# Normalising attention probabilities in the product that turns them

### What does this kernel compute?

```python
def blocked_attention(q, k, v, scale):
    def one_block(qblk):                       # 128 queries, all 512 keys
        sc = jnp.einsum('bqhgd,bkhd->bhgqk', qblk, k).astype(jnp.float32) * scale
        p = jax.nn.softmax(sc, axis=-1).astype(v.dtype)
        return jnp.einsum('bhgqk,bkhd->bqhgd', p, v)
...
def token_mixer(u, ...):                       # second stack, one call a layer
    ...
    ya = blocked_attention(qa, ka, va, 1.0 / math.sqrt(GQA_HEAD_DIM))      # grouped
    ...
    yb = blocked_attention(qb, kb, vb, 1.0 / math.sqrt(MLA_QK_DIM))        # latent
    gates = jax.nn.sigmoid((gl + b_gate).astype(jnp.float32)).astype(u.dtype)
    g_a, g_b = gates[..., :D_MODEL], gates[..., D_MODEL:]
    merged = g_a * (ya @ w_branch_a) + g_b * (yb @ w_branch_b)
    return merged @ w_o
```

### What was edited?

GpSimd no longer scales the probabilities of a second-mixer unit. It makes, for each unit and side, a 64-column block that has the inverted sum of each row on the diagonal (twice, once for each half of the rows). TensorE's transposition with the identity becomes a matmul in 32-bit numbers, with the probabilities as weights and that block as moving operand, so that the turned piece comes out scaled. The first mixer kind keeps its scaling and its transpositions.

```diff
+        fold = sb("fold", [P, HD])
+        diag = sb("diag", [P, 4, 2, HD])
...
-                                    mm = pe.transpose(bank[TURNED + t][:, at:at + HD], pbuf[rows, g % 4, side, j * P:(j + 1) * P],
-                                                      ident[rows, rows])
+                                    mm = pe.matmul(bank[TURNED + t][:, at:at + HD], pbuf[rows, g % 4, side, j * P:(j + 1) * P],
+                                                   diag[rows, g % 4, side, :], start=True, stop=True, skip_group_check=True)
...
                 pool.wait_ge(sums_inverted, g + 1)
+                if u["rows"]:
+                    if g >= 4:
+                        pool.wait_ge(turned_a, g - 3)
+                        pool.wait_ge(turned_b, g - 3)
+                    pool.tensor_tensor(diag[:, g % 4], fold[:].unsqueeze(1).broadcast_to([P, 2, HD]),
+                                       red[:, g % 4, 8:10].unsqueeze(2).broadcast_to([P, 2, HD]), ALU.mult).then_inc(probs_scaled, 1)
+                    continue
                 p = pbuf[:, g % 4, :, 0:u["keys"]]
...
+            pool.wait_ge(pool_made, 2)
+            pool.tensor_tensor(fold[:], ident[:, 0:HD], ident[:, HD:P], ALU.add).then_inc(fold_made, 1)
+            pool.wait_ge(fold_made, 1)
```

More of the change, by code:

```diff
@@ L322, in build @@
         up_done, rstd2_ready, cn_ready = sem("up_done"), sem("rstd2_ready"), sem("cn_ready")
-        constants_made = sem("constants_made")
+        constants_made, fold_made = sem("constants_made"), sem("fold_made")
         gate_ready, merged, merged_rounded, merged_split = (sem(n) for n in ("gate_ready", "merged", "merged_rounded", "merged_split"))
```

### What did one profiled run look like?

The page is one execution under the profiler, slowest core; times in us unless marked ns, Lnnn a source line. Parts: engine busy times, 40 slices in busy tenths (PEclk is TensorE's granted clock), DMA queues, the critical chain, the costliest instruction groups (busy, mean ns, idle before and its releaser), DMA issues.

```text
span 3399.6 us, 47968 instructions
## 1 busy us (share of the span) xinstructions
PE 3346.7 (98%) x18400; PEld 2744.6 (81%) x18400; DVE 2088.1 (61%) x2983; ACT 1530.3 (45%) x2396; POOL 1998.9 (59%) x2336
## 2 busy tenths in 40 slices
PE   9999999999999999999999999999999999999999
PEld 8888868888888888758888886788788877888887
DVE  5546776554754478886645667326766676238667
ACT  4334454333533354674333537434444556334444
POOL 6555655555665657755565558545655666546654
PEclk9999999999999999999999999999999999999999
DMA  5223303233222412203333220223222210332321
GB/s 175 82 86 118 105 24 124 75 112 112 87 100 87 137 65 93 78 2 96 113 112 112 76 83 20 63 88 124 99 100 92 91 57 14 94 117 85 113 100 62
DMA packets 89269, 303.70 MB, mean 89 GB/s; under 512 B 10449, under 2 KB 15057, under 8 KB 88657
## 3 DMA queue, kind: packets, MB, share of 16 engines
q1 hardware_dynamic: 86928, 298.53, 26.5%
q10 hardware_dynamic: 2112, 2.10, 0.2%
HBM read 296.39 MB, written 2.10 MB: 88 GB/s over the span
## 4 chain that ended last, share of the span: by engine, by line
PE 48%; DVE 7%; issue 1%; POOL 1%; ACT 1%; DMA 0%; DVEq 0%; ACTq 0%; POOLq 0%
PE bank L426 9%; PE bank L428 9%; PE bank L427 9%; PE bank L983 3%; PE bank L985 3%; PE bank L984 3%; DVE red L1347 1%; PE bank L1324 1%; PE scores L1270 1%; PE bank L2442 1%; PE bank L2444 1%; PE bank L2443 1%; PE bank L1289 1%; POOL extra_lo L415 1%; PE bank L657 1%
## 5 line engine op out<-in xcount | busy, mean ns | idle before, releaser
L415 POOL TENSOR_TENSOR w_lo<-w_raw,w_hi 128x256 fp32r<-128x256 f32 x1754 | 1371.7, 816 | 1068.7 <-ACT w_hi L388 819.4
L426 PE MATMUL bank<-xh,w_hi 128*128 128x512 f32 x2544 | 995.6, 391 | 3.9 <-issue 1.5
L428 PE MATMUL bank<-xh,w_lo 128*128 128x512 f32 x2544 | 988.6, 389 | 0.0
L427 PE MATMUL bank<-xl,w_hi 128*128 128x512 f32 x2544 | 988.4, 389 | 0.0
L388 ACT ACTIVATE w_hi<-w_raw 128x1024 fp32r<-128x1024 f32 (+2 forms) x485 | 499.1, 1039 | 696.4 <-DMA w_raw<-in_ffn_up 271.0
L426 PEld LDWEIGHTS bank<-xh,w_hi 128*128 128x128 f32 x2544 | 477.7, 188 | 105.2 <-issue 4.1
L428 PEld LDWEIGHTS bank<-xh,w_lo 128*128 128x128 f32 x2544 | 477.6, 188 | 99.2
L427 PEld LDWEIGHTS bank<-xl,w_hi 128*128 128x128 f32 x2544 | 477.8, 188 | 98.6 <-issue 1.4
L1106 DVE TENSOR_TENSOR y_tok<-y_tok,bank 128x512 f32<-128x512 f32 x232 | 157.4, 684 | 222.6 <-PE bank L985 222.6
L415 POOL TENSOR_TENSOR extra_lo<-extra_raw,w_hi 128x256 fp32r<-128x256 f32 x208 | 187.1, 931 | 138.6 <-ACT w_hi L388 119.1
L1140 DVE TENSOR_TENSOR work<-bank,sqsum 128x512 f32<-128x512 f32 x88 | 60.7, 690 | 268.1 <-PE bank L428 268.1
(11 more groups left out here) (462 smaller groups left out, 6173.6 us busy)
## 6 DMA issues: line engine op xcount, KB each, us to landing
w_raw<-in_ffn_up SPq DMA_DIRECT2D x176, 512.0 KB, 3.6
w_raw<-in_b_ffn_up SPq DMA_DIRECT2D x64, 512.0 KB, 3.6
extra_raw<-in_ffn_down SPq DMA_DIRECT2D x52, 512.0 KB, 4.6
w_raw<-in_b_gates SPq DMA_DIRECT2D x48, 512.0 KB, 3.5
extra_raw<-in_b_ffn_down SPq DMA_DIRECT2D x40, 512.0 KB, 4.6
w_raw<-in_od_in SPq DMA_DIRECT2D x33, 512.0 KB, 3.4
w_raw<-in_b_in SPq DMA_DIRECT2D x24, 512.0 KB, 4.2
w_raw<-in_ffn_down SPq DMA_DIRECT2D x20, 512.0 KB, 3.5
```

What stands on the lines that cost most here:

```text
L415: ins = pool.tensor_tensor(lo_of(g, part), raw_of(g, part), hi_of(g, part).bitcast(F32), ALU.subtract)
L426: pe.matmul(out, wh, hi, start=first, stop=False)
L427: pe.matmul(out, wh, lo, start=False, stop=False)
L428: return pe.matmul(out, wl, hi, start=False, stop=last)
```

### How long did it take before?

| what | us |
|---|---|
| time, median of 3 (3400.68 to 3401.79) | 3401.66 |
| the profiled execution: time | 3401.59 |
| the profiled execution: span | 3399.6 |
| TensorE busy in the span | 3346.7 (98%) |
| VectorE busy | 2088.1 (61%) |
| ScalarE busy | 1530.3 (45%) |
| GpSimd busy | 1998.9 (59%) |
| GpSimd's scaling of probabilities, L1416, all 88 units of both mixer kinds | 151.2 |
| TensorE's transpositions of the second mixer, L1289 | 44.7 |

### What was predicted before the run?

The prediction took TensorE to bound the second mixer: 3401.7 us before, plus 45 us for the longer turning, less 6 us of shorter waits, is 3440 us. Its range was 3416 to 3466 us in eight cases of ten.

### Faster or slower?

The edit cost 1.9% of the run time.

The changed kernel takes 3466.53 us (median of 4, 3465.93 to 3467.09) against 3401.72 us before: 64.8 us more, a ratio of 1.019 (95% interval 1.0177 to 1.0202).

What follows compares the result with a forecast made beforehand.

Steps and rivals of the forecast that it cites:

- TensorE is the limit in the second mixer's attention: Second mixer, grouped half: TensorE bounds the time, with nothing idle between a unit's transpositions, value products and next scores.
- A 32-bit product is issued twice, so sixteen transpositions become 32 matmuls: Turning of a unit on TensorE: sixteen new products should be 32 matmuls and 32 weight loads.
- The time of one of the 32: Turning on TensorE: a unit taken at 1.34 us, 0.70 us more, so 45 us in 64 units.
- its upper bound: Turning of a unit: 1.7 us if load and product run after each other, some 53 ns each.
- The relief of GpSimd lies almost wholly off the path: Second mixer: GpSimd's scaling is nearly always early; shorter TensorE waits give back 3 us a layer, 6 us in all.
- The sum: Whole kernel: 3401.7 us plus 45 us for the turning less 6 us of waits is 3440 us.

### Why was the prediction wrong in size and right in direction?

The prediction said slower, 3440 us, from 3416 to 3466 us. The measured time is 3466.53 us: half a microsecond outside the range, and 64.8 us over before where 38 us were forecast. The main cause is the turning of a unit (two heads, 128 queries): as 32-bit products it takes 1.82 us on TensorE where the transpositions took 0.64 us and the prediction put 1.34 us.

- **TensorE is the limit in the second mixer's attention.** Right for the changed kernel: it is busy 128.11 of 131.00 us of the stretch that holds the first layer's attention. For the kernel before it held only in part: from 2070 to 2090 us, in the grouped half, TensorE was busy 18.10 of 20 us and GpSimd 19.31.
- **A 32-bit product is issued twice, so sixteen transpositions become 32 matmuls.** Right: a unit's turning has 32 records, and TensorE's count grew by 1024.
- **The time of one of the 32.** This step failed, and it is the main cause of the size: a unit's turning was put at 1.34 us, 0.70 us more, 45 us in 64 units. It takes 1.82 us, 1.18 us more. With the transpositions put back alone, and GpSimd still relieved, the kernel took 3392.54 us; so the products cost 3466.5 - 3392.5 = 74.0 us, 1.16 us in a unit.
- **Why it was mis-sized.** The prediction read that a load of 128 columns "takes the same 138 against 136 ns" as one of 64 and leant on the transpositions' 40 ns for each. The 138 ns were of a transposition, the 136 ns of a 32-bit product with half as many columns. The load of 128 columns for a 32-bit product lasts 188 ns. The trace before had products' loads of 128 columns too, at the scores in the same stretch, with 184 ns.
- **What sets the pace.** The weight loads. With half of the streamed columns a unit's turning still took 1.79 us; with half of the weight columns it took 1.08 us, and the kernel 3422.66 us. A piece uses the upper or the lower half of TensorE's 128 rows: with all products on one row half each took 110 ns, and 57 ns with the halves in turn. A load of 128 columns lasts 53 ns longer than one of 64 (188 against 135 ns), so 128 columns are an estimate of 106 ns, nearly all of the 110 ns. So the loads of a row half follow each other, the products run behind them, and the two halves overlap. What limits a matmul to 34 ns with half of the weight columns stays open. The prediction named 1.7 us as its upper bound, but for another reason, load and product after each other; halving the columns should then have shortened it well below 1.79 us. As far as the range came so near the measured time by that bound, that is luck.
- **The relief of GpSimd lies almost wholly off the path.** This step failed too, by less. 6 us were put down to shorter waits; the relief alone gave 9.1 us (0.9971 of before, 0.9961 to 0.9982, or some 6 to 13 us). GpSimd was called nearly always early because it waited 18.5 us a layer for the inverted sums; only 1.5 us of that fell in the grouped half, where it was nearly full and where 3.55 of the first layer's 4.4 us were gained. TensorE's loads waited only 1.7 us a layer for its result. But its long operations held up VectorE: in the grouped half a product of two numbers a row took 508 ns on average in the kernel with the scaling and 160 ns without it, and the copies behind it, for which TensorE waits, came late. Whether a GpSimd that was as full but held up nobody would have cost the same is not shown; no run separates the two.
- **The sum.** 74.0 us of products less 9.1 us of relief make up the 64.8 us, but this must come out, as both are taken against the same kernel. What checks it are the traces: 64 units of 1.18 us are 75.5 us against 74.0, and with GpSimd relieved the time from the first to the last turning became 4.4 us shorter in the first layer and 5.1 us in the second, 9.5 us against 9.1.

The Trainium skill, page "TensorE: Matmul & The Clock Gate", section "LDWEIGHTS (loading the stationary operand)", puts the time of a load, in nanoseconds, at its number of weight columns divided by 1.2, whatever its rows. For 128 columns that is an estimate of 107 ns by this page. The trace agrees for the 32-bit products with 110 ns on one row half; the transpositions, sixteen in 0.64 us over two halves, or 80 ns for each in its half, came below it, and for them the measurement decides.

The Trainium skill, page "GPSIMD Engine Reference", section "1. Specifications", says that GpSimd shares its SBUF interfaces with VectorE and that VectorE's operations with two SBUF inputs contend. The trace agrees: the small operation has two SBUF inputs, and its mean in the grouped half fell from 508 to 160 ns when GpSimd was relieved.

### What carries over to other kernels?

To replace a transposition by a 32-bit product on a TensorE that is full, count the loads: the product is issued twice, and here each load of 128 columns took about 110 ns in its row half, so with only 64 columns to stream behind it the load set the time. Read the price of a load from a row of the same kind and the same number of columns. Work taken off an idle-looking GpSimd can still help: it was busy 59% of the span, but 19.31 of 20 us in the stage that gained. Read it stage by stage, and look for tiny VectorE operations whose mean is several times their minimum (508 against 161 ns here).

### What did the runs show of the hardware that was not expected?

- A VectorE operation on two numbers a row, with both inputs in SBUF, lasted up to 1.29 us beside a GpSimd operation and ended within 0.02 us of it (2089.12 against 2089.11 us), and 160 ns in the kernel with GpSimd relieved.
- TensorE's granted clock fell although TensorE was never idle for long. With every turning product on one row half the clock was 1.00 in the first unit and 0.50 (1.2 of 2.4 GHz) in the second, in which TensorE was busy 6.87 of 7.00 us. With half of the streamed columns it was 1.00 until 2150 us and 0.83 from there to 2170 us, at 9.66 us busy in each 10 us; 0.83 is a mean over stretches at 1.00 (2160 to 2162 us) and at 0.50 (2156 to 2158 us). The changed kernel, with all columns on both halves, kept 1.00 through the stage.
